# Expert weights in transfers of two pieces, into a ring of two double places

### What is the reference?

```python
D_MODEL, N_EXPERTS, EC_FACTOR, D_EXPERT = 2048, 16, 2, 1024      # float32

def expert_choice_ffn(h, w_router, w_gate, w_up, w_down):
    shp = h.shape
    xt = h.reshape(-1, shp[-1])
    cap = EC_FACTOR * xt.shape[0] // N_EXPERTS                   # 128 latent, 32 context tokens
    affin = jax.nn.softmax((xt @ w_router).astype(jnp.float32), axis=-1)
    gates, idx = lax.top_k(affin.T, cap)
    xs = xt[idx]
    hid = jax.nn.silu(jnp.einsum('ecd,edf->ecf', xs, w_gate)) * jnp.einsum('ecd,edf->ecf', xs, w_up)
    y = jnp.einsum('ecf,efd->ecd', hid, w_down) * gates[..., None].astype(xt.dtype)
    out = jnp.zeros_like(xt).at[idx.reshape(-1)].add(y.reshape(-1, shp[-1]))
    return out.reshape(shp)
```

### Which lines change?

Two pieces that follow one another come in one transfer, and the ring has two places of two pieces. For w_gate and w_up a pair is the two row halves of one block of 256 columns, each laid out as before. For w_down it is one block of 512 columns, in rows of 2 KB; `raw_piece` picks a piece's 256 columns from it. A transfer waits until both pieces of the pair two before it have been split. The splits, their order and the matmuls stay as they were.

```diff
@@ -332,6 +332,14 @@
         raw_f = expt("raw_f", [P, NRAW_F, KF, CF])
         hi_f, lo_f = expt("hi_f", [P, NSPL_F, KF, CF], F32R), expt("lo_f", [P, NSPL_F, KF, CF], F32R)
 
+        def raw_piece(n):
+
+            if n < PIECES_E - D // CF:
+                return raw_f[:, n % NRAW_F]
+            i, z = n % NRAW_F // 2, n % 2
+            pair = raw_f[:, 2 * i:2 * i + 2].rearrange("p z r n -> p (z r n)").rearrange("p (r n) -> p r n", r=KF)
+            return pair[:, :, z * CF:(z + 1) * CF]
+
         xT = expt("xT", [P, KT, 2 * CAP], F32R)
         hid = expt("hid", [P, FE // P, 2 * CAP], F32R)
         part = expt("part", [P, 2, 2 * CAP])
@@ -379,7 +387,7 @@
             sem(n) for n in ("ms2_ok", "root2_ok", "rs_ok", "rs_out", "lmax_ok", "lexp_ok", "aff_ok"))
         tab_in, h_mid, h_in = sem("tab_in"), sem("h_mid"), sem("h_in")
         aff_tr, affT_ok, top_ok, top_tr, gate_ok = (sem(n) for n in ("aff_tr", "affT_ok", "top_ok", "top_tr", "gate_ok"))
-        raw_f_in = [sem(f"raw_f_in{i}") for i in range(NRAW_F)]
+        raw_f_in = [sem(f"raw_f_in{i}") for i in range(2)]
         f_hi_ok, f_lo_ok, f_used = sem("f_hi_ok"), sem("f_lo_ok"), sem("f_used")
         part_ok, gsum_ok, usum_ok, silu_ok, hid_ok, hid_hi, hid_lo = (
             sem(n) for n in ("part_ok", "gsum_ok", "usum_ok", "silu_ok", "hid_ok", "hid_hi", "hid_lo"))
@@ -487,16 +495,18 @@
                     sp.wait_ge(lo_ok, g - NRAW + 1)
                 sp.dma_start(raws[slot(g)], src).then_inc(raw_in[slot(g)], 16)
             with sp.Fori(0, NE) as e:
-                n = 0
-                units = [(w, c, kg) for c in range(FE // CF) for w in (w_gate, w_up) for kg in range(KT // KF)]
-                units += [(w_down, c, 0) for c in range(D // CF)]
-                for w, c, kg in units:
-
-                    sp.wait_ge(f_lo_ok, e * PIECES_E + n + 1)
-                    src = w[bass.ds(e, 1), kg * KF * P:(kg + 1) * KF * P, c * CF:(c + 1) * CF]
-                    sp.dma_start(raw_f[:, n % NRAW_F],
-                                 src.rearrange("e (r p) n -> p (e r) n", p=P)).then_inc(raw_f_in[n % NRAW_F], 16)
-                    n += 1
+                units = [(w, c) for c in range(FE // CF) for w in (w_gate, w_up)]
+                units += [(w_down, c) for c in range(D // CF // 2)]
+                for i, (w, c) in enumerate(units):
+
+                    sp.wait_ge(f_lo_ok, e * PIECES_E + 2 * i + 2)
+                    dst = raw_f[:, 2 * (i % 2):2 * (i % 2) + 2]
+                    if i < 2 * (FE // CF):
+                        src = w[bass.ds(e, 1), :, c * CF:(c + 1) * CF].rearrange("e (z r p) n -> p (e z) r n", z=2, p=P)
+                    else:
+                        src = w[bass.ds(e, 1), :, 2 * c * CF:2 * (c + 1) * CF].rearrange("e (r p) n -> p (e r) n", p=P)
+                        dst = dst.rearrange("p z r n -> p (z r n)").rearrange("p (r n) -> p r n", r=KF)
+                    sp.dma_start(dst, src).then_inc(raw_f_in[i % 2], 16)
 
 
         @block.tensor
@@ -1066,8 +1076,8 @@
 
             def split_f(n, e):
 
-                act.wait_ge(raw_f_in[n % NRAW_F], e * (16 * PIECES_E // NRAW_F) + 16 * (n // NRAW_F + 1))
-                nc.scalar.activation(hi_f[:, n % NSPL_F], raw_f[:, n % NRAW_F], ACT.Copy).then_inc(f_hi_ok, 1)
+                act.wait_ge(raw_f_in[n // 2 % 2], e * (16 * PIECES_E // 4) + 16 * (n // 4 + 1))
+                nc.scalar.activation(hi_f[:, n % NSPL_F], raw_piece(n), ACT.Copy).then_inc(f_hi_ok, 1)
 
             for n in range(NSPL_F):
                 split_f(n, 0)
@@ -1422,7 +1432,7 @@
             def split_f(n, e):
 
                 dve.wait_ge(f_hi_ok, e * PIECES_E + n + 1)
-                nc.vector.tensor_tensor(lo_f[:, n % NSPL_F], raw_f[:, n % NRAW_F], hi_f[:, n % NSPL_F].bitcast(F32),
+                nc.vector.tensor_tensor(lo_f[:, n % NSPL_F], raw_piece(n), hi_f[:, n % NSPL_F].bitcast(F32),
                                         ALU.subtract).then_inc(f_lo_ok, 1)
 
             def modulate(j, arrived, before):
```

### What does the profiler show before the change?

The page is one execution under the profiler, slowest core; times in us unless marked ns, Lnnn a source line. Parts: engine busy times, 40 slices in busy tenths (PEclk is TensorE's granted clock), DMA queues, the critical chain, the costliest instruction groups (busy, mean ns, idle before and its releaser), DMA issues.

```text
span 3680.0 us, 52503 instructions
## 1 busy us (share of the span) xinstructions
PE 3337.8 (91%) x21052; PEld 3006.4 (82%) x21052; DVE 2169.9 (59%) x2375; ACT 1769.2 (48%) x1916; POOL 572.7 (16%) x611
## 2 busy tenths in 40 slices
PE   5899999997889989997759999999999999999991
PEld 4677777776768877786549999999999999999991
DVE  5634333453552245233787777777777777777774
ACT  5633433553552245223335555555555555555552
POOL 1054045002221013101210000000000000000001
PEclk9999999998999999998979999999999999999995
DMA  7765455586114411342558888888888888888876
GB/s 274 265 221 192 171 182 176 191 284 234 59 35 162 159 61 30 122 150 87 187 172 263 265 275 267 260 266 252 278 270 270 275 268 260 262 262 263 276 234 254
DMA packets 544952, 775.87 MB, mean 211 GB/s; under 512 B 16160, under 2 KB 409600, under 8 KB 536144
## 3 DMA queue, kind: packets, MB, share of 16 engines
q1 hardware_dynamic: 507072, 616.60, 50.2%
q0 software_dynamic: 37776, 157.84, 13.2%
HBM read 708.19 MB, written 66.19 MB: 210 GB/s over the span
## 4 chain that ended last, share of the span: by engine, by line
PE 75%; DVE 8%; ACT 5%; DMA 5%; POOL 4%; issue 3%; ACTq 0%; POOLq 0%; DVEq 0%
PE PS L787 29%; PE PS L789 12%; PE PS L571 12%; PE PS L743 10%; DVE wlo L1146 2%; PE PS L691 2%; ACT whi L860 1%; DMA arena_ab<-k_rope 1%; PE PS L662 1%; PE PS L710 1%; DVE lo_f L1425 1%; PE PS L518 1%; PE PS L665 1%; PE PS L678 1%; PE PS L519 1%
## 5 line engine op out<-in xcount | busy, mean ns | idle before, releaser
L787 PE MATMUL PS<-xT,hi_f 128*128 128x320 f32 x4096 | 1055.1, 346 | 0.0
L1425 DVE TENSOR_TENSOR lo_f<-raw_f,hi_f 128x2048 fp32r<-128x2048 f32 x384 | 878.9, 2289 | 255.2 <-ACT hi_f L1070 250.4
L789 PE MATMUL PS<-xT,lo_f 128*128 128x160 f32 x4096 | 965.9, 236 | 0.0
L1146 DVE TENSOR_TENSOR wlo<-raw,whi 128x2048 fp32r<-128x2048 f32 x204 | 471.8, 2330 | 661.2 <-ACT whi L860 660.7
L789 PEld LDWEIGHTS PS<-xT,lo_f 128*128 128x128 f32 x4096 | 782.3, 191 | 0.0
L1070 ACT ACTIVATE hi_f<-raw_f 128x2048 fp32r<-128x2048 f32 x384 | 733.0, 1909 | 96.9 <-PE PS L789 92.0
L787 PEld LDWEIGHTS PS<-xT,hi_f 128*128 128x128 f32 x4096 | 768.7, 188 | 0.0
L860 ACT ACTIVATE whi<-raw 128x2048 fp32r<-128x2048 f32 x204 | 387.3, 1916 | 538.9 <-PE PS L743 293.0
L787 PE MATMUL PS<-hid,hi_f 128*128 128x320 f32 x2048 | 533.7, 346 | 0.0
L789 PE MATMUL PS<-hid,lo_f 128*128 128x160 f32 x2048 | 482.8, 236 | 0.0
L789 PEld LDWEIGHTS PS<-hid,lo_f 128*128 128x128 f32 x2048 | 390.7, 191 | 0.0
(11 more groups left out here) (274 smaller groups left out, 4747.7 us busy)
## 6 DMA issues: line engine op xcount, KB each, us to landing
raw_f<-w_gate SPq DMA_DIRECT2D x128, 1024.0 KB, 4.9
raw_f<-w_up SPq DMA_DIRECT2D x128, 1024.0 KB, 5.0
raw_f<-w_down SPq DMA_DIRECT2D x128, 1024.0 KB, 5.1
raw<-w_ada SPq DMA_DIRECT2D x96, 1024.0 KB, 5.1
raw<-w_in SPq DMA_DIRECT2D x60, 1024.0 KB, 5.5
raw<-w_out SPq DMA_DIRECT2D x48, 1024.0 KB, 5.2
arena_ab<-x_sample POOLq DMA_DIRECT2D x8, 1024.0 KB, 12.0
arena_cd<-x_sample POOLq DMA_DIRECT2D x8, 1024.0 KB, 6.2
```

Source lines behind the costliest of these rows:

```text
L787: nc.tensor.matmul(PS[:, b + m, 0:2 * CAP], hi_f[:, n % NSPL_F, r, w], x, start=(kt == 0), stop=False, skip_group_check=True)
L789: ins = nc.tensor.matmul(PS[:, b + m, 0:CAP], lo_f[:, n % NSPL_F, r, w], x[:, 0:CAP], start=False, stop=(kt == last_kt), skip_group_check= ...
L1146: nc.vector.tensor_tensor(wlos[slot(n)], raws[slot(n)], whis[slot(n)].bitcast(F32), ALU.subtract).then_inc(lo_ok, 1)
L1425: nc.vector.tensor_tensor(lo_f[:, n % NSPL_F], raw_f[:, n % NRAW_F], hi_f[:, n % NSPL_F].bitcast(F32), ALU.subtract).then_inc(f_lo_ok, 1)
```

### How long did it take before?

| | before |
|---|---|
| median of 3 runs | 3696.39 us |
| the profiled execution's own time | 3681.82 us |
| its span | 3680.0 us |
| TensorE busy (matmul) | 3337.8 us, 91% |
| VectorE busy | 2169.9 us, 59% |
| ScalarE busy | 1769.2 us, 48% |
| hardware DMA queue | 507,072 packets, 616.60 MB, 50.2% of 16 engines |
| chain that ended last: TensorE, VectorE, ScalarE, DMA | 75%, 8%, 5%, 5% |

### What was predicted before the run?

TensorE was taken to bound the expert stage, busy 148.93 of 150 us. With 0 from issues, 0 to 1 us per expert from late pairs and nothing from the stages ahead, 3696 + 4 gave 3700 us, range 3683 to 3728.

### What happened to the run time?

The edit cost 0.61% of the run time.

The changed kernel takes 3717.9 us (median of 8 runs, 3707.77 to 3733.09) against 3697.87 us before (8 runs, 3676.87 to 3708.3): a ratio of 1.0061, 95% interval 1.0032 to 1.009. The medians lie 20.0 us apart, and the interval stands for 12 to 33 us.

What follows compares the result with a forecast made beforehand.

Steps and rivals of the forecast that it cites:

- the side that had been given 0.26: Whole kernel: the outcome slower by over 0.3%, chance 0.26, against 0.65 for within 0.3% and 0.09 for faster.
- the sum behind 3700 us: Whole kernel: 0 from issues, 0 to 1 us per expert from late pairs, nothing from stages ahead: 3696 + 4.
- TensorE sets the pace, and a better supply can bring at most 0.3%: Expert stage: TensorE busy 148.93 of 150 us, idling about 12 us over some 1,660 us, not waiting for weights.
- The lead of a transfer: Expert weight ring: 13.2 us before; after, 8.8 us for a pair's first piece, against an estimated landing of 8.4 us.
- the 3.3 us of the sum: Weight transfers: a pair's second piece, 1.05 MB at 320 GB/s, adds 3.3 us to a landing of 5.1 us.
- A pair that meets the gathers and scatters lands some 6 us later, near 14 us: Expert weight transfers: a pair meeting the indirect gathers and scatters lands near 14 us, so 5 us late.
- Most of that is covered, because the split copies run three pieces ahead, so 0 to 1 us per expert: Expert stage: split copies run three pieces, 13 us, ahead of TensorE and need 4.2, leaving 0 to 1 us per expert.
- The strongest way to the other side: w_down part: late pair holds ScalarE's partial-sum copies, 4.3 us slack; 2 us in 16 experts, 32 us, 3728 us.
- Nothing from the rows of 2 KB or the fewer issues: Weight transfers: 0 from issues; w_down rows of 2 KB and half the issues may ease a pair's landing.

### Why it came out slower, within the range but not as the likeliest case

The change brought expert weights in transfers of 2 MB, two pieces at a time, into two double places. The kernel went from 3697.87 to 3717.9 us, ratio 1.0061 (1.0032 to 1.009). The forecast was 3700 us, range 3683 to 3728, no change the likeliest. The measured time lies in the range, but the change came out on the side that had been given 0.26, so the range was wide enough and the sum behind 3700 us was not right.

**The main cause.** At the start of each expert a pair of pieces is in flight together with the indirect adds of the previous expert's results, and lands in 15 us instead of 7.7. ScalarE waits for it 6.5 us, and since each transfer starts when the pair before it in the ring has been split, the delay goes round the ring and shrinks by only about 1.5 us a turn. What is left holds up the split of a w_down piece, and behind that split, in the order of the program, stand the last copies of `hid` (the product of the w_gate and w_up parts, which the w_down matmuls read), which had 0.4 us of slack. TensorE idles there 24.9 us, in fifteen of the sixteen experts, and is busy 7.7 us more, in part at half clock: together the 32.6 us by which the expert stage grew, from 1663.4 to 1696.0 us in the profiled executions. The medians of the whole kernel differ by 20.0 us, with an interval of 12 to 33.

Two experiments show it. Without the indirect adds the same pairs give a stage of 1665.3 us and an idle time of 1.0 us. With only the split of that one piece moved behind the `hid` copies, and the pairs as late as ever, the stall is gone and the stage is 1672.8 us: 23.2 of the 32.6 us come back.

**TensorE sets the pace, and a better supply can bring at most 0.3%.** Held. TensorE was busy 148.93 of 150 us and idled 16.1 us in the whole stage, and no variant had a stage shorter than the 1663.4 us of before.

**The lead of a transfer (from its issue until ScalarE wants the piece) shrinks from 13.2 to 8.8 us, and a pair lands in 8.4 us, which just fits.** Nearly right: the landing is 7.7 us, since the second megabyte added 2.6 us and not the 3.3 us of the sum. The lead was not measured by itself. It is rather shorter than 8.8 us, as without the indirect adds ScalarE still waited for weights, 1.6 us at a time; but there the pairs cost only 1.9 us in the stage. The Trainium skill ("DMA: Bandwidth & Descriptors", Anatomy of one DMA) gives a fixed part of about 2.0 us and then bytes at 436 GB/s, fitted on GpSimd's transfers. An estimate by that page is 4.4 us for a piece and 6.8 us for a pair. The traces have 5.1 and 7.7 us for SyncE's, within a microsecond of it, and the second megabyte adds 2.6 us here and 2.4 us by the page.

**A pair that meets the gathers and scatters lands some 6 us later, near 14 us.** Met by the measured 15.0 us, but in part by luck. The 6 us were the longest landing of a single transfer, 11.1 us, less the usual 5.1. In that trace the long landings belong to transfers issued as the adds ended and the gathers began; the transfer issued between the two adds landed in 5.8 us. So the 6 us came from another meeting than the one that stretched the pair. Without the adds a pair that met the gathers took up to 10.9 us.

**Most of that is covered, because the split copies run three pieces ahead, so 0 to 1 us per expert.** This is the step that failed. The measured loss is 32.6 / 16 = 2.0 us per expert. Three pieces of split weights do cover the weights themselves: in the stage TensorE's matmuls waited only for `hid`, 24.9 us, and for `y_s` (the expert's finished results), 16.1 us as before, and never for a split piece. But ScalarE and VectorE work in program order, and what stands behind a late split, here sums and copies with a slack of their own, is late with it. The cover was read from the ring of split pieces; it had to be read from whatever comes next on the same two engines.

**The strongest way to the other side: a late pair holds up ScalarE's copies, 2 us in each expert, 32 us in all.** This mechanism is the one that came, and the stage lost 2.0 and 32.6 us. The place was wrong: the forecast named the sums of the w_down part, with 4.3 us of slack, where the place was the last piece of `hid`, with 0.4 us. That slack could be read from the timeline of the kernel before (`hid` done at 2421.50, its matmul at 2421.86), and nothing in the forecast's working led to the 2 us, so that they fit is luck.

**Nothing from the rows of 2 KB or the fewer issues.** Held: with w_down in 1 KB rows again the kernel took 3720.95 us, with an idle time ahead of `hid` of 24.5 us against 24.9. The fewer issues brought nothing that shows; the queue's share of the DMA engines fell from 50.2% to 48.0%.

**What stays open.** Why a pair that meets the adds takes 15 us. And about 9 us of the stage remained when the `hid` copies were put ahead of the late split: 2.8 us more waiting at the output transposes, 3.6 us ahead of weight loads, and one stretch of half clock behind a wait of 1.95 us are seen in the trace, their causes not tried.

### What carries over to other kernels?

Two transfers in one freed nothing here, where the queue was not the limit, and they cost lead: the wait is for both pieces to be free, the landing is of both, and the first can't be used meanwhile. Started in pairs but landing singly the same weights cost nothing (3685.48 us against 3689.05).

The slack of a transfer is not the depth of the ring behind it alone. Look at what the engine that waits for it does next, in program order, find the tightest of these deadlines, and set against it the worst landing, not the median: here 15 us, once per round of the loop, and 0.4 us of slack. The worst landing of a trace holds for that size of transfer and for what it met there: the kernel before had 11.1 us.

When a delay stands in front of a ring, compare the ring's turn with the consumer's: 14.9 against 16.4 us here, so a delay of 6.5 us outlives three turns.

### What did the runs show of the hardware?

A transfer of 2 MB landed in a median of 7.7 us, one of 1 MB in 5.1: twice the bytes cost 1.5 times the wait. Among the indirect adds 2 MB took 15 us, while 1 MB issued between the two adds took 5.8 us. The longest 1 MB landings, up to 11.1 us, began as the adds ended and the gathers were issued. Without the adds the longest were 10.9 us for 2 MB and 7.5 us for 1 MB.

Idle times of up to 2.1 us on an otherwise busy TensorE were followed by a granted clock of 0.50 (1.2 GHz) in two cases of fifteen, from about 1.6 us after work had gone on and for some three and a half microseconds; the other thirteen were not. In the kernel with the split moved, one such stretch came behind an idle time of 1.95 us. In the kernel before, whose longest idle time in the stage was 1.1 us, the clock stayed at 1.00 in every stretch read from the middle of the expert stage. The two stretches cost an estimated 3.4 us, on top of 24.9 us of idling.
